# Second block: the pool stage's work on ScalarE and VectorE in a written-out order, and half of a layer norm's scale and shift on ScalarE

## The diff under test

ScalarE and VectorE no longer run the pool phase through `cut_phase`; the splits, the gate multiplies (`pool_gated`), the high copies (`pool_higher`) and the low subtracts (`pool_lower`) are written out one by one, and the last subtract runs beside the first tile of out0. The silu of the last gate chunk comes after the split of the third pool tile, and ScalarE's high copy waits for the bank release instead of a semaphore of its own. In mem_v1 two splits are issued ahead of the second half of the turn (`ahead=2`), and in that half (groups 4 to 7) ScalarE does the scale and shift from PSUM that VectorE did. The diff, without the two hunks that only name semaphores:

```diff
@@ -353,14 +352,17 @@
                 eng.tensor_tensor(lo[:, s, 0:size], raw[:, r, 0:size], hi[:, s, 0:size].bitcast(F32),
                                   ALU.subtract).then_inc(lo_ready, 1)
 
-        def cut_phase(eng, act, name, evict, between=None):
+        def cut_phase(eng, act, name, evict, between=None, ahead=None):
 
 
             p = phases[name]
             for c in range(p.chunks):
                 for t in range(p.tpc):
                     m = c * p.tpc + t
-                    split(eng, act, p.tile0 + m + 2)
+                    if ahead is None or m != ahead + 1:
+                        split(eng, act, p.tile0 + m + 2)
+                    if ahead is not None and m == ahead:
+                        split(eng, act, p.tile0 + m + 3)
                     if between is not None:
                         between(m)
                 evict(c)
@@ -599,7 +601,17 @@
 
             for g in range(first, first + 4):
                 if u == 3:
-                    eng.wait_ge(t_y, g + 1)
+                    if g < 4:
+                        eng.wait_ge(t_y, g + 1)
+                    else:
+                        eng.wait_ge(t_t, 8 * u + g + 1)
+                        eng.wait_ge(t_lo, 8 * u + g - 1)
+                        for b in range(2):
+                            k = 2 * g + b
+                            ins = eng.activation(ytmp[:, g % 2, b * 256:(b + 1) * 256], XP[g % 4][:, b * 256:(b + 1) * 256],
+                                                 ACT.Identity, scale=colv[:, 48 + k:49 + k], bias=colv[:, 80 + k:81 + k])
+                        ins.then_inc(t_ya, 1)
+                        eng.wait_ge(t_ya, g - 3)
                     eng.activation(HIGHER[u][:, 2 * g:2 * g + 2, :], blocks(ytmp[:, g % 2, :]), ACT.Copy).then_inc(t_hi, 1)
                     continue
                 eng.wait_ge(t_t, 8 * u + g + 1)
@@ -625,7 +637,7 @@
                 ins.then_inc(t_lo, 1)
 
             for g in range(first, first + 4):
-                if u == 3:
+                if u == 3 and g < 4:
                     eng.wait_ge(t_t, 8 * u + g + 1)
                     if g >= 2:
                         eng.wait_ge(t_lo, 8 * u + g - 1)
@@ -638,8 +650,8 @@
                         lower(g - 1)
                 else:
                     lower(g)
-            if u == 3:
-                lower(first + 3)
+            if u == 3 and first == 0:
+                lower(3)
 
 
         class Heads:
@@ -1285,21 +1297,29 @@
                 if m % 2 == 0 and m:
                     silu_gate0(m // 2 - 1)
 
-            def pool_evict(c):
-                act.wait_ge(pool_sum, c + 1)
+            def pool_higher(c):
+                left_wait(act, phases["pool"], c)
                 act.activation(o2h[:, PG * c:PG * c + PG, :], sblk[:, BB + PG * c:BB + PG * c + PG, :], ACT.Copy).then_inc(pm_h, 1)
 
             cut_phase(act, True, "in0_branch", no_evict, between=beside_branch)
             cut_phase(act, True, "in0_gate", no_evict, between=beside_gate0)
-            silu_gate0(5)
-            act.wait_ge(tile_used, phases["in0_gate"].end[0])
+            pool0 = phases["pool"].tile0
+            act.wait_ge(tile_used, pool0)
             act.wait_ge(a_val, 1)
             act.activation(o2h[:, BB:KT, :], sblk[:, 24:28, :], ACT.Copy).then_inc(a_hi, 1)
-            cut_phase(act, True, "pool", pool_evict)
+            split(act, True, pool0 + 2)
+            silu_gate0(5)
+            split(act, True, pool0 + 3)
+            pool_higher(0)
+            split(act, True, pool0 + 4)
+            pool_higher(1)
+            split(act, True, pool0 + 5)
+            pool_higher(2)
+            pool_higher(3)
             cut_phase(act, True, "out0", no_evict)
             act_rstd(act, 3)
             act.wait_ge(stored, 32)
-            cut_phase(act, True, "mem_v1", full_evict(act, "mem_v1", mem_values), between=turns(3))
+            cut_phase(act, True, "mem_v1", full_evict(act, "mem_v1", mem_values), between=turns(3), ahead=2)
             cut_phase(act, True, "kvs_k", no_evict)
             def beside_q(m):
                 if m < 6:
@@ -1665,7 +1685,7 @@
                                   ALU.subtract).then_inc(p_lo, 1)
                 dve.wait_ge(p_lo, g + 1)
 
-            def pool_evict(c):
+            def pool_gated(c):
                 p = phases["pool"]
                 chunk_wait(dve, p, c)
                 dve.wait_ge(silu_done, 1 + (PG * c + PG + 1) // 2)
@@ -1675,23 +1695,38 @@
                     ins = dve.scalar_tensor_tensor(gate, G[:, 2 * pair_of(p, c) + b // 2, b % 2 * TOK:(b % 2 + 1) * TOK],
                                                    colv[:, 112 + j:113 + j], gate, ALU.mult, ALU.mult)
                 left(ins, p, c)
-                left_wait(dve, p, c)
-                dve.sem_inc(pool_sum, 1)
+
+            def pool_lower(c):
                 dve.wait_ge(pm_h, c + 1)
                 k = slice(PG * c, PG * c + PG)
                 dve.tensor_tensor(o2l[:, k, :], sblk[:, BB + PG * c:BB + PG * c + PG, :], o2h[:, k, :].bitcast(F32),
                                   ALU.subtract).then_inc(pm_l, 1)
 
+            def beside_out0(m):
+                if m == 0:
+                    pool_lower(3)
+
             cut_phase(dve, False, "in0", copy_evict(dve, "in0", 24, sblk), between=beside_in0)
             cut_phase(dve, False, "in0_branch", copy_evict(dve, "in0_branch", 0, sblk), between=beside_branch)
             phase_over(dve, "in0_branch")
             cut_phase(dve, False, "in0_gate", copy_evict(dve, "in0_gate", 12, sblk), between=pool_group)
+            pool0 = phases["pool"].tile0
+            split(dve, False, pool0 + 2)
+            pool_gated(0)
+            split(dve, False, pool0 + 3)
+            pool_gated(1)
             dve.wait_ge(a_hi, 1)
             dve.tensor_tensor(o2l[:, BB:KT, :], sblk[:, 24:28, :], o2h[:, BB:KT, :].bitcast(F32), ALU.subtract).then_inc(a_lo, 1)
-            cut_phase(dve, False, "pool", pool_evict)
-            cut_phase(dve, False, "out0", residual_evict(dve, "out0", ALPHA, ready=8, stats=True))
+            split(dve, False, pool0 + 4)
+            pool_gated(2)
+            pool_lower(0)
+            pool_lower(1)
+            split(dve, False, pool0 + 5)
+            pool_gated(3)
+            pool_lower(2)
+            cut_phase(dve, False, "out0", residual_evict(dve, "out0", ALPHA, ready=8, stats=True), between=beside_out0)
             dve_scale(dve, 3)
-            cut_phase(dve, False, "mem_v1", no_evict, between=turns(3))
+            cut_phase(dve, False, "mem_v1", no_evict, between=turns(3), ahead=2)
 
             def beside_kvs(m):
                 if 2 <= m < 10:
```

More of the change, by code:

```diff
@@ L186, in program @@
                                                       sem("t_nm"), sem("t_xn"))
-        t_t, t_y, t_hi, t_lo = sem("t_turned"), sem("t_y"), sem("t_hi"), sem("t_lo")
+        t_t, t_y, t_ya, t_hi, t_lo = sem("t_turned"), sem("t_y"), sem("t_y_act"), sem("t_hi"), sem("t_lo")
         t_bn, t_agg, x_res = sem("t_bn"), sem("t_agg"), sem("x_res")
@@ L212, in program @@
         b_val, b_hi, b_lo = sem("b_value"), sem("b_hi"), sem("b_lo")
-        half_added, gate_sum, up_sum, up_mul, pool_sum = (sem("half_added"), sem("gate_sum"), sem("up_sum"),
-                                                          sem("up_mul"), sem("pool_sum"))
+        gate_sum, up_mul = sem("gate_sum"), sem("up_mul")
         def kview(w):
```

## The computation

```python
def multiscale_pool(u, pool_w, pool_scale):
    ...  # trailing means over 2, 4, 8, 16 positions minus the token, per group of 384 channels
    mixed = jnp.einsum('bsgc,gcd->bsgd', pooled, pool_w).reshape(B, S, BRANCH_WIDTH)
    return mixed * pool_scale

for i in range(DEPTH_2):
    ...
    branch_in, gate_b, mem_q, gate_m = jnp.split(u, split_at, axis=-1)
    branch = multiscale_pool(branch_in, pool_w[i], pool_scale[i])      # i == 0
    mem_o = memory_attention(mem_q, mem, w_mem_kv[i])
    mixed = jnp.concatenate([branch * jax.nn.silu(gate_b), mem_o * jax.nn.silu(gate_m)], axis=-1)
    y = mixed @ w_out[i]
    h = layer_norm(DEEPNORM_ALPHA * h + y, ln_g[i], ln_b[i])
```

## Baseline

| | |
|---|---|
| median of 3 runs | 2033.76 us (2032.54 to 2034.07) |
| profiled execution | 2033.74 us |
| its span on the core | 2032.0 us |
| TensorE matmul busy | 2001.1 us (98%) |
| VectorE busy | 1239.0 us (61%) |
| ScalarE busy | 866.2 us (43%) |
| mean granted TensorE clock | 0.997 |
| chain of work that ended last | TensorE 94%, VectorE 3%, ScalarE 1%, issue 1%, DMA 1% |

### Its profile

The page is one execution under the profiler, slowest core; times in us unless marked ns, Lnnn a source line. Parts: engine busy times, 40 slices in busy tenths (PEclk is TensorE's granted clock), DMA queues, the critical chain, the costliest instruction groups (busy, mean ns, idle before and its releaser), DMA issues.

```text
span 2032.0 us, 24665 instructions
## 1 busy us (share of the span) xinstructions
PE 2001.1 (98%) x10731; PEld 1718.2 (85%) x10731; DVE 1239.0 (61%) x1105; ACT 866.2 (43%) x806; POOL 21.8 (1%) x62
## 2 busy tenths in 40 slices
PE   7999999999999999999999999999999999999998
PEld 6888988888888888888888888888878888888886
DVE  6665556655666664456666545657865864566665
ACT  5444344445544443334444435343434433344542
POOL 2000000000000000000000000000000000000000
PEclk9999999999999999999999999999999999999999
DMA  9756455475565655565555666745485655554552
GB/s 340 233 167 186 125 167 165 153 264 193 189 206 174 199 185 189 187 198 194 187 186 194 250 209 202 233 150 183 154 328 186 218 186 189 185 157 150 195 199 88
DMA packets 295000, 393.22 MB, mean 194 GB/s; under 512 B 6414, under 2 KB 225355, under 8 KB 293227
## 3 DMA queue, kind: packets, MB, share of 16 engines
q1 hardware_dynamic: 292032, 365.19, 55.4%
q0 software_dynamic: 2400, 26.28, 3.3%
q10 hardware_dynamic: 459, 0.16, 0.0%
HBM read 383.22 MB, written 8.39 MB: 193 GB/s over the span
## 4 chain that ended last, share of the span: by engine, by line
PE 94%; DVE 3%; ACT 1%; issue 1%; DMA 1%; SPq 0%; DVEq 0%; ACTq 0%
PE G L383 37%; PE G L387 18%; PE G L428 11%; PE G L430 11%; PE G L429 11%; PE SB L687 1%; DVE hl_ring L353 1%; ACT hl_ring L350 1%; PE OB L708 1%; DMA xt<-in_x 1%; DVE ytmp L634 0%; PE G L450 0%; PE G L449 0%; PE G L448 0%; DVE ringscr L1655 0%
## 5 line engine op out<-in xcount | busy, mean ns | idle before, releaser
L353 DVE TENSOR_TENSOR hl_ring<-raw,hl_ring 128x2048 fp32r<-128x2048 f32 (+1 forms) x348 | 784.0, 2256 | 522.5 <-ACT hl_ring L350 522.0
L350 ACT ACTIVATE hl_ring<-raw 128x2048 fp32r<-128x2048 f32 (+1 forms) x348 | 655.1, 1886 | 589.4 <-PE G L430 309.4
L383 PE MATMUL G<-ahl,hl_ring 128*128 128x512 f32 x2112 | 666.0, 397 | 0.0
L387 PEld LDWEIGHTS G<-ahl,hl_ring 128*128 128x128 f32 x2112 | 397.3, 188 | 93.0
L387 PE MATMUL G<-ahl,hl_ring 128*128 128x256 f32 x2112 | 415.3, 278 | 0.0
L383 PE MATMUL G<-ops,hl_ring 128*128 128x512 f32 x1216 | 384.7, 398 | 1.3 <-DVE hl_ring L353 1.3
L383 PEld LDWEIGHTS G<-ahl,hl_ring 128*128 128x128 f32 x2112 | 321.9, 189 | 0.8 <-issue 0.5
L387 PEld LDWEIGHTS G<-ops,hl_ring 128*128 128x128 f32 x1216 | 228.7, 188 | 53.5
L387 PE MATMUL G<-ops,hl_ring 128*128 128x256 f32 x1216 | 239.3, 278 | 0.0
L383 PEld LDWEIGHTS G<-ops,hl_ring 128*128 128x128 f32 x1216 | 185.6, 189 | 1.8 <-DVE hl_ring L353 1.5
L428 PE MATMUL G<-hl_ring,hhl 128*128 128x512 f32 x352 | 137.1, 390 | 0.0
(11 more groups left out here) (335 smaller groups left out, 1726.5 us busy)
## 6 DMA issues: line engine op xcount, KB each, us to landing
raw<-in_w_in SPq DMA_DIRECT2D x120, 1024.0 KB, 5.4
raw<-in_w_out SPq DMA_DIRECT2D x48, 1024.0 KB, 5.2
raw<-in_w_ffn_gate SPq DMA_DIRECT2D x44, 1024.0 KB, 5.1
raw<-in_w_ffn_up SPq DMA_DIRECT2D x44, 1024.0 KB, 5.1
raw<-in_w_ffn_down SPq DMA_DIRECT2D x40, 1024.0 KB, 5.2
raw<-in_w_kv_shared SPq DMA_DIRECT2D x24, 1024.0 KB, 5.2
raw<-in_w_mem_kv SPq DMA_DIRECT2D x16, 1024.0 KB, 5.1
ahl<-memop_scratch POOLq DMA_DIRECT2D x2, 4096.0 KB, 15.0
```

What stands on the lines that cost most here:

```text
L350: eng.activation(hi[:, s, 0:size], raw[:, r, 0:size], ACT.Copy).then_inc(hi_ready, 1)
L353: eng.tensor_tensor(lo[:, s, 0:size], raw[:, r, 0:size], hi[:, s, 0:size].bitcast(F32), ALU.subtract).then_inc(lo_ready, 1)
L383: eng.matmul(G[:, 2 * pair + b, :], hi[:, s, w], p.rhs(k), start=first and q == 0, stop=False)
L387: last = eng.matmul(G[:, 2 * pair + b, 0:TOK], lo[:, s, w], p.rhs(k)[:, 0, :], start=False, stop=final and q == len(ks) - 1)
```

## Forecast, written ahead of the run

TensorE was taken to bound the kernel, busy 2001.1 of 2032.0 us, so only its own waits could be won back: 5.27 + 1.7 + 1.34 = 8.3 us, giving 2025.5 us, range 2023.5 to 2029.3 us.

## Measured

Change in run time: -0.43%.

| | before | after |
|---|---|---|
| median | 2033.65 us of 6 runs (2032.54 to 2034.93) | 2024.72 us of 6 runs (2024.65 to 2025.91) |
| ratio, 95% interval | | 0.9957 [0.9947, 0.9967] |
| profiled execution, its span | 2033.74, 2032.0 us | 2025.91, 2024.2 us |
| TensorE busy | 2001.1 us | 1999.6 us |
| VectorE busy | 1239.0 us | 1234.2 us |

The kernel is 8.9 us faster by the medians. The profiled executions are only 7.8 us apart, because the one of after began worse: its first weight matmul started at 19.70 us against 18.44 before, in a part of the program that the change doesn't touch.

A forecast was written before the change was run, and what follows sets the result against it.

The forecast's parts named there:

- The three waits go and give 5.27 us.: Pool stage: TensorE's waits of 1.38, 1.11 and 2.78 us for VectorE's gate multiply all go, 5.27 us.
- the forecast's 0.2 to 1.5 us: Pool stage: each group's gate multiply is done about 0.2 to 1.5 us before TensorE needs the bank.
- The slow clock behind the 2.78 us wait goes and gives 1.7 us.: Start of output projection: clock halves for about three microseconds after the wait; an idle-free entry gives back about 1.7 us.
- a clock that dips anyway: Thin spot: the granted clock dips even with the new order, which may keep part of the gain; no size given.
- The layer norm's wait of 1.34 us goes.: Layer norm: split issued ahead of the turn of groups 4 to 7, ScalarE taking its scale and shift; 1.34 us goes.
- the last low part ready about 2 us ahead of its readers: Layer norm: the turn still ends near 1596, before its readers at about 1598.
- The third tile of the output projection might come only 0.5 us ahead of its use.: Output projection, thin spot: third tile's split comes only about 0.5 us ahead of its use, may keep part of the gain.
- The transfers might eat the gain: Output projection: 6.08 us weight-tile stall outgrows its slack of about 4 us, reaches TensorE on several tiles; time near 2033 us.

## Looking back

### Why the prediction was right, and which terms were off

The main cause is the place of VectorE's gate multiply. In the pool stage this multiply empties the PSUM banks that TensorE needs next. Other work cuts values into a high part, copied by ScalarE, and a low part, subtracted by VectorE: the weight tiles (the weight split) and the results of each group. In the old order the multiply stood behind an earlier copy and subtract and the next weight split, and TensorE stood still three times (1.38, 1.11 and 2.78 us). With the new order these waits are gone and the stretch from the first pool matmul to the first of the output projection is 12.95 us instead of 18.81. With the pool stage's order changed alone the kernel took 2026.2 us against 2033.8. With the changed kernel's third multiply put behind two subtracts of 1.82 us together, one wait of 1.23 us came back and the time rose by 1.5 us.

With the third multiply put behind a weight split as well, the wait was 3.43 us and the stretch 3.59 us longer. So moving one multiply back on VectorE, with ScalarE's new order kept, brings back 3.59 of the 5.86 us. The share of ScalarE's new order is not separated by any run. In the kernel before, VectorE itself sat idle for ScalarE's copies, 1.64 us ahead of the first late multiply and 0.97 and 0.84 us ahead of the third. In the changed kernel, where the order differs on both engines, it has no wait for ScalarE ahead of these multiplies.

The forecast of a fall of 8.3 us, to 2025.5 us, came close to the measured 2024.72 us. Two of its three terms were somewhat too small, and the third, for the clock, held in one profiled execution of the old order and not in another. Its steps:

- *The three waits go and give 5.27 us.* They went, but this term was too small: the stage is 5.86 us shorter. The multiplies of the first three groups ended 1.5, 1.8 and 0.5 us before TensorE took the banks, against the forecast's 0.2 to 1.5 us. The idle time that the profile prints starts at the modelled end of the last matmul, and matmuls overlap. Ahead of the first wait one matmul started at 1466.08 and the next at 1467.73, 1.65 us later, where they otherwise follow by 0.12 us. The wait thus cost 1.53 us, not 1.38, and the matmul behind it took longer (0.35 us instead of 0.28). The price of a wait is read from start to start.
- *The slow clock behind the 2.78 us wait goes and gives 1.7 us.* In the profiled execution of before this was so: the output projection's stretch lost 1.65 us. But the sum took it as a fixed companion of that wait, and it isn't one. With the layer norm changed alone, the same three waits were there within 0.02 us and the clock stayed at its full 2.4 GHz in the profiled execution. The stretch was then 0.48 us longer than in the changed kernel, 0.4 us of it because the weights of the third tile came late, a delay that the slow clock had covered. So the term was worth 1.65 us in the one profiled execution and 0.48 us in the other; that both kinds mix among the executions is inferred from the ten times of that kernel, four at 2030.9 to 2031.1 us and six at 2032.0 to 2032.7 us. With a single wait of 3.43 us put into the changed kernel the clock fell to 1.2 GHz; with one of 1.23 us it did not. The forecast also named a clock that dips anyway: in the changed kernel's profiled execution it did not.
- *The layer norm's wait of 1.34 us goes.* It went and gave 1.6 us by the stage behind it, again more than the printed idle time. With the layer norm changed alone the time fell by 1.8 us. The forecast had the last low part ready about 2 us ahead of its readers; it was ready 1.7 us ahead (1590.3 against 1592.0). The forecast named both parts of this change, but one suffices: moving the scale and shift of half of the groups to ScalarE left no wait with the splits in their old order, while the new order of the splits alone left a wait of 0.22 us, in one execution each.
- *The third tile of the output projection might come only 0.5 us ahead of its use.* It was ready 1.3 us ahead: its split ended at 1483.6, and TensorE came to it near 1484.9.
- *The transfers might eat the gain, since TensorE comes some 7 us earlier and the 4 MB copy that runs beside the weight loads only some 2.5 us.* They did not reach TensorE. From the first pool matmul on, TensorE's work in the output projection comes 7.5 us earlier (5.86 + 1.65), while the 4 MB copy starts only 3.4 us earlier. ScalarE's longest wait for a weight tile of the projection was 4.19 us, for the eighth tile; before it was 6.08 us, for the seventh, which was still ready 3.8 us before TensorE came to it. After:

```profile
1502.16 1.92 ACT L349 ACTIVATE hl_ring<-raw 128x2048 fp32r<-128x2048 f32 x1 [4.19 <-DMA raw<-in_w_out]
1504.11 2.29 DVE L352 TENSOR_TENSOR hl_ring<-raw,hl_ring 128x2048 fp32r<-128x2048 f32 x1 [3.39 <-ACT hl_ring L349]
```

The eighth tile is ready at 1506.4, and TensorE, which takes 5.44 us for a tile, comes to it at 1474.00 + 7 x 5.44 = 1512.1, so 5.7 us are to spare.

By stages the fall adds to 5.86 + 1.65 + 1.6 = 9.1 us, and the medians are 8.9 us apart. Executions of the old order in which the clock stayed whole may make up the difference, but that share was not measured, and 0.2 us is also within the spread of the times.

### What to carry to other kernels

Where TensorE alternates between banks, put the instruction that frees a bank first on the evicting engine; copies and subtracts that only a later phase reads can stand behind it. Look too at what that engine itself waits for ahead of this instruction. Price a wait from start to start of the matmuls around it, not by the printed idle time: here the four waits print as 6.6 us and cost about 7.5 us. Before dividing work and reordering it as well, look whether one of the two already clears the wait.

### What the runs showed of the hardware

- Whether the granted clock falls behind a wait does not follow from the wait's length alone. Behind 2.78 us (with 1.38 and 1.11 us of waits shortly before) it was 0.50 in one execution and 1.00 in another, of a kernel that differs only in later stages and had waits within 0.02 us of these. Behind a single 3.43 us it fell, behind a single 1.23 us it did not, in one profiled execution each.
- Both times that it fell, it did so after the engine had resumed: in the kernel before the matmuls started at 1478.54 and ran slow from 1479.4 to 1482.4, and behind the 3.43 us wait they started at 1476.21 and ran slow from 1477.7 to 1481.1. Each matmul of 512 columns then took 0.63 instead of 0.39 us, and the next one followed by 0.43 instead of 0.23 us.
- ScalarE needs 0.55 us for the scale and shift of 128x256 from PSUM, VectorE 0.54 us, so the work changed engines at its old price.
